# Attention's row of maxima through DRAM instead of TensorE, and a head's loads issued by ScalarE

### What does this kernel compute?

```python
s = (jnp.einsum('bqhd,bkhd->bhqk', qn, k_nope)
     + jnp.einsum('bqhd,bkd->bhqk', qr, k_rope)).astype(jnp.float32) * scale
p = jax.nn.softmax(s, axis=-1).astype(v.dtype)
return jnp.einsum('bhqk,bkhd->bqhd', p, v)
```

### What was edited?

TensorE's four matmuls for each row of maxima and ScalarE's copy go away. SyncE stores `mx4` to a DRAM tensor of 512 numbers, waits for that, and loads it back into row 96 of `qT` with the queries put in order by the second transfer's access pattern; the sign moves into the constant row of the keys. The loads of a head move from SyncE to ScalarE's own stream of instructions, in between the exponentials.

```diff
-                def turn_row(n):
-                    pe.wait_ge(s["mx4_made"], n + 1)
-                    wait_bank7(pe, "row", n)
-                    for q in range(4):
-                        ins = pe.matmul(ps[0:1, 7, q * P:(q + 1) * P], mx4[n % 2][:, q:q + 1], c.ident,
-                                        start=True, stop=True)
-                    ins.then_inc(s["row_turned"], 1)
...
-                def take_row(n):
-                    g0, h, qb = starts[n]
-                    a.wait_ge(s["row_turned"], n + 1)
-                    a.activation(qT[h % 2][0][KQ:KQ + 1, 512 * qb:512 * (qb + 1)], ps[0:1, 7, :], ACT.Copy, scale=-1.0
-                                 ).then_inc(s["row_made"], 1)
...
+                def load_row(n):
+                    g0, h, qb = starts[n]
+                    dst = qT[h % 2][0][KQ:KQ + 1, 512 * qb:512 * (qb + 1)].bitcast(F32).rearrange("o (q p) -> o q p", q=4)
+                    by_tile = d["max_row"][n % 2].rearrange("(p q) -> q p", q=4).unsqueeze(0)
+                    sp.wait_ge(s["mx4_made"], n + 1)
+                    sp.dma_start(d["max_row"][n % 2].rearrange("(p q) -> p q", q=4), mx4[n % 2][:].bitcast(F32)
+                                 ).then_inc(row_out[n % 2], 16)
+                    sp.wait_ge(row_out[n % 2], 16 * (n // 2 + 1))
+                    sp.dma_start(dst, by_tile, allow_slow_non_contiguous=True).then_inc(row_in[n % 2], 16)
...
                     if j % 8 == 0:
-                        pe.wait_ge(s["row_made"], block_no(g) + 1)
+                        n = block_no(g)
+                        pe.wait_ge(row_in[n % 2], 16 * (n // 2 + 1))
...
             @block.scalar
             def _(a):
+                def load(h):
+                    b = h % 2
+                    for w, arrived in ((0, hi_in), (1, lo_in)):
+                        rows = slice(MN * h, MN * (h + 1))
+                        a.dma_start(kT[b][w][0:MN, :].bitcast(F32), d["kn"][w, rows, :]).then_inc(arrived[b], 16)
+                        a.dma_start(qT[b][w][0:MN, :].bitcast(F32), d["qn"][w, rows, :]).then_inc(arrived[b], 16)
+                        a.dma_start(qT[b][w][MN:KQ, :].bitcast(F32), d["qr"][w, KR * h:KR * (h + 1), :]).then_inc(arrived[b], 16)
...
+                    for w in range(2):
+                        a.dma_start(vals[b][w][:, :, 0:MV].bitcast(F32), d["v"][w, :, :, MV * h:MV * (h + 1)].rearrange("t p e -> p t e")
+                                     ).then_inc(v_in[b], 16)
...
+                load(0)
+                load(1)
                 for g in range(-AHEAD, TOTAL + 1):
                     if g in out_slot:
                         take_out(out_slot[g])
                     if 0 <= g + LATE < TOTAL:
                         exponentials(g + LATE)
-                    if g in row_slot:
-                        take_row(row_slot[g])
+                    if g >= SLOTS and g % SLOTS == 0 and g // SLOTS < MH - 1:
+
+                        h = g // SLOTS
+                        a.wait_ge(s["scored"], h * SLOTS)
+                        a.wait_ge(s["mixed"], h * SLOTS)
+                        load(h + 1)
...
-                    for part, value in ((kT[b][0][KQ:KQ + 1, :], 1.0), (kT[b][1][KQ:KQ + 1, :], 0.0),
+                    for part, value in ((kT[b][0][KQ:KQ + 1, :], -1.0), (kT[b][1][KQ:KQ + 1, :], 0.0),
```

More of the change, by code:

```diff
@@ L1057, in attention_phase @@
     TOTAL = MH * SLOTS
+    d["max_row"] = nc.dram_tensor("max_row", (2, 512), F32, kind="Internal").ap()
     starts = [(h * SLOTS + 8 * qb, h, qb) for h in range(MH) for qb in range(NB)]
@@ L1069, in attention_phase @@
         mx, den = sb("mx", [P, 8]), sb("den", [P, 4])
-        mx4 = [sb(f"mx4_{b}", [P, 4]) for b in range(2)]
+        mx4 = [sb(f"mx4_{b}", [P, 4], F32R) for b in range(2)]
         hi_in = [c.sem(f"m_hi_in{b}") for b in range(2)]
@@ L1074, in attention_phase @@
         o_out = [c.sem(f"m_o_out{b}") for b in range(2)]
-        names = ("constant_rows scored hi_made raw_made lo_made mixed unit_scored unit_reduced mx4_made row_turned row_made "
+        names = ("constant_rows scored hi_made raw_made lo_made mixed unit_scored unit_reduced mx4_made "
                  "oT_made out_turned den_made o_made").split()
         s = {n: c.sem("m_" + n) for n in names}
+        row_out = [c.sem(f"m_row_out{b}") for b in range(2)]
+        row_in = [c.sem(f"m_row_in{b}") for b in range(2)]
         NBH = NB * MH
@@ L1085, in attention_phase @@
         out_slot = {g0 + (8 if qb < 4 else 2): n for n, (g0, h, qb) in enumerate(starts)}
-        bank7 = []
-        for g in range(-AHEAD, TOTAL + 1):
-            if g in row_slot:
[L1089 to L1098, removed]
         def unit_bank(n):
@@ L1106, in _, with store_out @@
             def _(sp):
[L1107 to L1127, removed]
+                def load_row(n):
[7 more added lines that the diff above has]
+                    sp.dma_start(dst, by_tile, allow_slow_non_contiguous=True).then_inc(row_in[n % 2], 16)
+                def store_out(n):
+                    g0, h, qb = starts[n]
                     sp.wait_ge(s["o_made"], n + 1)
@@ L1130, in _ @@
                                  ).then_inc(o_out[n % 2], 16)
+                for g in range(-AHEAD, TOTAL + 1):
+                    if g in row_slot:
+                        load_row(row_slot[g])
+                    if g in out_slot:
+                        store_out(out_slot[g])
                 for b in range(2):
@@ L1191, in mix @@
                     ins.then_inc(s["mixed"], 1)
-                def turn_row(n):
-                    pe.wait_ge(s["mx4_made"], n + 1)
-                    wait_bank7(pe, "row", n)
-                    for q in range(4):
-                        ins = pe.matmul(ps[0:1, 7, q * P:(q + 1) * P], mx4[n % 2][:, q:q + 1], c.ident,
-                                        start=True, stop=True)
-                    ins.then_inc(s["row_turned"], 1)
                 def turn_out(n):
                     pe.wait_ge(s["oT_made"], n + 1)
-                    wait_bank7(pe, "out", n)
+                    wait_from_one(pe, s["o_made"], n)
                     for q in range(4):
@@ L1213, in _ @@
                         unit(g + AHEAD)
-                    if g in row_slot:
-                        turn_row(row_slot[g])
                     if 0 <= g < TOTAL:
@@ L1222, in _ @@
             def _(a):
+                def load(h):
[5 more added lines that the diff above has]
+                        a.dma_start(qT[b][w][MN:KQ, :].bitcast(F32), d["qr"][w, KR * h:KR * (h + 1), :]).then_inc(arrived[b], 16)
+                        if h < 2:
+                            a.dma_start(kT[b][w][MN:KQ, :].bitcast(F32), d["kr"][w]).then_inc(arrived[b], 16)
+                    for w in range(2):
+                        a.dma_start(vals[b][w][:, :, 0:MV].bitcast(F32), d["v"][w, :, :, MV * h:MV * (h + 1)].rearrange("t p e -> p t e")
+                                     ).then_inc(v_in[b], 16)
                 def exponentials(g):
@@ L1281, in reduce @@
                         v.wait_ge(s["unit_reduced"], n + 1)
-                        wait_from_one(v, s["row_turned"], m - 1)
+                        if m >= 2:
+                            v.wait_ge(row_out[m % 2], 16 * (m // 2))
                         if qb < 4:
```

### What did one profiled run look like?

How to read it: one execution, slowest core, us unless ns; L and a number is a source line. 1 busy time by engine, 2 the same in 40 slices (tenths; PEclk the granted TensorE clock), 3 DMA queues, 4 the chain that set the end, 5 groups by cost and what they waited for, 6 DMA issues and landing times. The chain is left out here.

```text
span 3885.8 us, 51505 instructions
## 1 busy us (share of the span) xinstructions
PE 3559.1 (92%) x19453; PEld 2991.9 (77%) x19453; DVE 2205.4 (57%) x3803; ACT 1532.3 (39%) x1959; POOL 218.2 (6%) x132
## 2 busy tenths in 40 slices
PE   5999969997999999999599739999999999999991
PEld 4888868875777777776477628999999999999991
DVE  4444457766777777776355454555555555545545
ACT  2111134444666666666223213433333333333335
POOL 0000000001000000000011100100000000000100
PEclk9999989998999999999899859999999999999995
DMA  2112145656211222200433124555555555555546
GB/s 105 60 59 74 53 156 202 217 212 140 53 20 39 55 53 53 53 8 5 144 135 135 76 87 142 162 168 169 158 176 157 157 172 163 167 167 157 165 127 241
DMA packets 314712, 470.46 MB, mean 121 GB/s; under 512 B 79073, under 2 KB 215009, under 8 KB 311905
## 3 DMA queue, kind: packets, MB, share of 16 engines
q1 hardware_dynamic: 302816, 426.94, 34.8%
q0 software_dynamic: 11776, 41.95, 5.1%
HBM read 352.83 MB, written 116.00 MB: 121 GB/s over the span
## 5 line engine op out<-in xcount | busy, mean ns | idle before, releaser
L63 PE MATMUL psum<-xeT_hi,w_hi 128*128 128x320 f32 x2048 | 635.2, 310 | 0.0
L64 PE MATMUL psum<-xeT_lo,w_hi 128*128 128x320 f32 x2048 | 633.5, 309 | 0.0
L65 PE MATMUL psum<-xeT_hi,w_lo 128*128 128x320 f32 x2048 | 633.5, 309 | 0.0
L1915 ACT ACTIVATE w_hi<-w_raw 128x2048 fp32r<-128x2048 f32 x192 | 358.6, 1908 | 295.5 <-PE psum L65 199.5
L1993 DVE TENSOR_TENSOR w_lo<-w_raw,w_hi 128x2048 fp32r<-128x2048 f32 x192 | 432.3, 2285 | 40.3 <-ACT w_hi L1915 40.3
L1228 ACT ACTIVATE p_hi<-psum 128x1024 fp32r<-128x1024 f32 x272 | 279.1, 1026 | 360.6 <-PE psum L65 360.6
L1275 DVE TENSOR_REDUCE mx<-psum 128x1 f32<-128x1024 f32 x256 | 312.9, 1224 | 168.9 <-PE psum L1152 168.9
L63 PEld LDWEIGHTS psum<-xeT_hi,w_hi 128*128 128x128 f32 x2048 | 385.1, 188 | 1.0
L64 PEld LDWEIGHTS psum<-xeT_lo,w_hi 128*128 128x128 f32 x2048 | 385.2, 188 | 0.6
L65 PEld LDWEIGHTS psum<-xeT_hi,w_lo 128*128 128x128 f32 x2048 | 385.2, 188 | 0.0
L1293 DVE TENSOR_TENSOR p_lo<-p_raw,p_hi 128x1024 fp32r<-128x1024 f32 x272 | 333.2, 1225 | 82.8 <-ACT p_raw L1230 79.5
(11 more groups left out here) (323 smaller groups left out, 6835.2 us busy)
## 6 DMA issues: line engine op xcount, KB each, us to landing
w_raw<-in_w_gate SPq DMA_DIRECT2D x64, 1024.0 KB, 6.2
w_raw<-in_w_up SPq DMA_DIRECT2D x64, 1024.0 KB, 9.4
w_raw<-in_w_down SPq DMA_DIRECT2D x64, 1024.0 KB, 5.2
rec<-rec SPq DMA_DIRECT2D x20, 768.0 KB, 3.6
recb<-rec SPq DMA_DIRECT2D x20, 768.0 KB, 5.1
xa<-in_x SPq DMA_DIRECT2D x20, 512.0 KB, 4.4
xb<-in_x SPq DMA_DIRECT2D x20, 512.0 KB, 6.0
xo<-in_x SPq DMA_DIRECT2D x20, 512.0 KB, 3.4
```

The lines of the kernel that those rows point to most:

```text
L63: pe.matmul(out, a[0], b[0], start=first, stop=False)
L64: pe.matmul(out, a[0], b[1], start=False, stop=False)
L65: return pe.matmul(out, a[1], b[0], start=False, stop=last)
L1915: a.activation(w_hi[n % 4][:], raw[n % 4][:], ACT.Copy).then_inc(s["hi_made"], 1)
```

### How long did it take before?

| what | value |
|---|---|
| median of three runs | 3886.72 us (3886.06 to 3886.9) |
| profiled execution, its own time | 3887.53 us |
| profiled execution, span | 3885.8 us |
| TensorE busy between 930 and 1850 us (attention), granted clock | 917.22 of 920.00 us, 1.00 |
| ScalarE, VectorE busy in the same stretch | 560.97 us, 669.09 us |
| store of a block's output, `o`, 128 KB: median from issue to landing | 2.0 us |
| loads `v_hi`, `v_lo` of a head, 640 KB each: median from issue to landing in attention | 17.7 us, 20.4 us |
| `dx`, a 2 KB load: median from issue to landing | 2.7 to 2.9 us |
| second exponential ahead of the block's end, L1230: start, duration | 1219.72 us, 1.02 us |
| first matmul of exact scores of the slot after next, L63 | 1227.84 us |

### What was expected?

TensorE was taken to bound attention, busy 917.22 of 920.00 us. 3886.7 - 44 (rows) + 88 (holds) + 18 (start) = 3949 us, plus a microsecond or two for clock: 3950 us, range 3900 to 3995.

### Faster or slower?

Change in run time: +2.1%.

The changed kernel takes 3967.13 us (median of four runs, 3962.87 to 3968.75) against 3886.81 us (3886.06 to 3887.2) before: the ratio is 1.0206, with a 95% interval of 1.0193 to 1.0219, so it is slower by 80 us. The profiled execution, the fastest of the four, took 3962.87 us, 75.3 us more than the profiled one before; the traces are compared on that difference, and the 5 us by which the medians differ more are in no trace.

What follows compares the result with a forecast made beforehand.

Steps and rivals of the forecast that it cites:

- the rows: Attention loop: TensorE no longer turns the rows of maxima, 1.12 us for each of 39 rows, -44 us.
- the holds: Attention loop: ScalarE, held issuing loads, leaves TensorE idle about 14.7 us a head, six heads, +88 us.
- the start: Before the first exponential: both heads' loads go first on ScalarE, moving it from 914.79 to about 933.4, +18 us.
- The prediction's rival: ScalarE's queue takes descriptors without holding the engine, some 4 us a head, 3843 us; faster by over 0.2% had 0.13.
- 14.7 us of idle time a head: TensorE at each head's loads: ScalarE's 18.6 us, then 2.05 us of exponentials, less 6.0 us of work in hand.
- a microsecond or two in all for the clock: Whole kernel: a lower clock after the holds adds a microsecond or two to 3949 us, giving 3950 us.
- the 18.6 us of issues: ScalarE's stream: a head's eight transfers together last 18.6 us, as read on SyncE before, the last issue holding 14.41 us.
- The saving of 1.12 us: TensorE's slots: one with a row turn takes 4.37 us, one without 3.25 us, so 1.12 us saved for each row.
- slack of 6.0 us: From maxima ready at 1220.69 to the block's first score at 1227.84, less 1.1 us: 6.0 us for the row.
- two transfers at 2.0 to 2.9 us: The row's way through DRAM: store at 2.0 us to small load at 2.9 us, together 4 to 6 us, which fits.
- tight blocks: Slow-side risk in the loop: a row 1 us late for 31 tight blocks would add 31 us.

### Why was the prediction right, and where it was off?

The change took the turn of the maxima off TensorE, sent the row through DRAM by SyncE, and put a head's loads into ScalarE's stream. It was forecast to cost 63 us, 3950 us in all, in a range of 3900 to 3995; it cost 80 us, 3967.13 us, a ratio of 1.0206. The sum had three terms. In the traces they measure 35.2 us gained in the attention loop where 44 were forecast for the rows, 86.8 us lost to the holds where 88 were forecast, and 24.4 us lost at the start where 18 were. (The first two come from pairs of kernels, with and without the row's transfers and with the loads on SyncE or on ScalarE; with the third they add up to 76.0 us, and the traces differ by 75.3.)

**The main cause, and it was forecast.** ScalarE's stream is held while it issues a head's loads. The issue of the last of eight transfers is held for about 14 us (14.08 in the first of six heads), ScalarE takes no exponential for 16.5 us, TensorE runs out of work that does not need one and stands for 11.8 us, six times over: 70.6 us of idle time. With only the loads moved to ScalarE and the row left on TensorE, the kernel took 3993.52 us, with the same six stops (71.2 us idle); its loop was 86.8 us longer than before. With the loads spread over the slots, the same transfers from the same engine, the stops were gone and the kernel took 3858.49 us. With the values' two transfers issued first, the same bytes held ScalarE for 8.2 us in place of 18.3, and its stop of TensorE fell from 11.8 to 1.75 us in the first of the six heads. The trace of before held the reading: SyncE's issue of that transfer had lasted 14.41 us, harmless there because SyncE had nothing else to do. The prediction's rival, that ScalarE's queue takes the transfers without holding the engine (3843 us), did not come about.

**The size of a hold.** The forecast was 14.7 us of idle time a head, and a microsecond or two in all for the clock. The idle time was 11.8 us. The sum let the 18.6 us of issues begin when the last exponentials ended, but they began about 2 us before that (1057.10 against 1058.97), and TensorE then had work for 6.7 us, not 6.0. The clock, though, costs more than forecast: each stop brought it from 1.00 to 0.50, and about 2.3 us of matmuls were lost before it rose again, near 14 us over six heads. The loop of the kernel with only the loads moved is 14.5 us a head longer, 87 us in all; 0.4 us a head beyond idle time and clock was not followed. That 87 stands so near the forecast 88 is luck: the idle time was put too high and the clock too low.

**What was gained.** The saving of 1.12 us of TensorE for each row was right: slots that took 4.36 us take 3.23. The row's new way fits its slack of 6.0 us in most blocks, but seven rows came late, by 6.1 us in total, which the sum had not counted. Between the loops with and without the row's transfers, loads on ScalarE in both, the gain is 35.2 us where 44 were forecast; one of the 39 rows lies ahead of that stretch, and some 2 us stay unexplained. The step that was mis-sized is "two transfers at 2.0 to 2.9 us" each. The load of 512 separate numbers takes 4.0 to 4.4 us, more than the small load it was taken from. With the median store of 1.6 us the two come to 5.8 us, which fills the slack almost wholly, and the seven rows whose store took 2.7 to 3.5 us were late. (The slack was read to 1227.84 us, given above as the first matmul of the scores; that is the start of its weight load, and the matmul starts at 1228.07. TensorE waits for the row ahead of that load, so 6.0 us stands.)

**The step that failed: the start.** The prediction let the first exponential wait for ScalarE alone, at 933.4, 18 us late. ScalarE was indeed free at 934.00. But the row was later: its load, sent at 915.53 while head 1's loads filled the DMA engines, had landed only at 937.25, so that the first exponential started at 940.21, 25.4 us after its time of before. Of this, 18.6 us are the wait that was forecast, 1.85 come from an attention that began later, and 4.9 are the row. With the row turned on TensorE and copied by ScalarE, and the loads on ScalarE, the first exponential started at 936.51; with head 1's loads out of the way the row's load took 4.4 us in place of 21.7. The prediction let rows be late only in "tight blocks" and by 1 us. Beside a head's loads it is much more: with the values' transfers issued first the row of maxima came to be sent while the loads were still moving, TensorE stood 4.5 to 7.2 us for it in each of six heads, 42.8 us for all rows of the loop, and the kernel took 3954.5 us in spite of the shorter hold.

**Could the loads have stayed on SyncE?** No. With the row through DRAM and the loads on SyncE the kernel took 3988.16 us: the row's store stands behind the held issue, and TensorE waited 96.9 us for rows in the loop. Both engines that were tried are held when they issue a head's loads in this burst (ScalarE for 14.08 us, SyncE for 14.73 us in the last issue), and what stands behind it in their streams is late.

The Trainium skill's "DMA: Bandwidth & Descriptors", "Issuing engines are not separate DMA queues", says that DMAs of several engines run on the same 16 DMA engines and interleave, and that issuing from several saves only the time "on the sequencer it takes to initiate the DMA, which is usually small relative to the DMA itself". The traces agree with the first half: the load of the 2 KB row, issued by SyncE, needed 21.7 us beside ScalarE's loads and 4.4 without them. They are an exception to the "usually" of the second: seven of a head's eight issues took 0.46 to 0.63 us each, but the last was held for 14.08 us, where its transfer takes 19.6 us from issue to landing (median).

The same page, "Why a DMA increments its semaphore by 16 and not by 1", says that a DMA is spread over the largest number of engines, up to 16, that divides the slowest dimension (other than 1) of both its patterns. The row's second transfer has 4 there on both sides; an estimate by that rule is four engines with 128 numbers each. No run here shows how many it used.

What stays open is why the last issue is held. With the same bytes, the place of the values' transfers in the order (their pieces are 256 bytes, those of the keys and queries 10 KB) decides how long, but no run varied the size of the pieces alone. About 2 us of the 75 are in an attention that begins 1.85 us later in the changed kernel's trace; they were not followed. Nor were the stores of the row that took 2.7 to 3.5 us with the DMA engines almost idle.

### What carries over to other kernels?

Before a DMA issue moves into the stream of a computing engine, read how long that issue lasts in the trace of before, and not only when the transfer lands: a long issue does no harm where nothing stands behind it (14.41 us on SyncE in the kernel before), and delays all that stands behind it elsewhere. Spread the issues, so that each finds room under an operation that already runs (28 us faster than the kernel before, where the burst was 80 us slower), and keep them clear of small transfers that others wait for. A store and a load through DRAM can replace a little work on the engine that bounds, if their slack is checked at the loaded moments too, not only at the quiet ones.

### What did the runs show of the hardware that was not expected?

- How long an issue is held depends on the order: with the two transfers of the values, in pieces of 256 bytes, last, the last issue was held for 14.08 us; with them first, the second of them for 1.94 us and the next transfer's for 2.79 us, and all eight took 8.2 us instead of 18.3.
- A small transfer issued by another engine is not spared by the loads: a 2 KB store landed after 1.6 us (median in the changed kernel) and needed 8.7 to 9.5 us beside 640 KB loads; a 2 KB load of single numbers needed 4.4 us without them and 21.7 beside them.
- The granted clock fell from 1.00 to 0.50 within a stop of 11.8 us, and after a stop of 7.19 us the matmuls ran at 0.50 too (1084.6 to 1088.0).
- An issue on ScalarE's queue runs beside an exponential (1037.11 to 1037.57 within 1037.04 to 1038.07), and the exponentials behind it were not late.
